# Moving the next stage's V projection into the attention loop of a two-layer encoder

### Which function is being tuned?

```python
def dilated_attention_mixer(h, w_in, w_out, rel_table):
    z = h @ w_in
    qkv = z[..., :B_QKV].reshape(bsz, s, B_N_GROUPS, 3, B_HEADS, B_HEAD_DIM)
    gate = z[..., B_QKV:]
    for gi, (window, dil) in enumerate(B_GROUPS):      # (128,1), (512,4), (2048,16)
        o, lse = dilated_window_group(qkv[:, :, gi, 0], qkv[:, :, gi, 1], qkv[:, :, gi, 2], ...)
    wts = jax.nn.softmax(jnp.stack(lses), axis=0)
    o = jnp.einsum('gbsh,gbshd->bshd', wts, jnp.stack(outs))
    y = o.reshape(bsz, s, B_WIDTH) * jax.nn.silu(gate)
    return y @ w_out
```

### What does the change do?

The V projection is cut into units of up to four key blocks (32 matmuls into one bank and one eviction by ScalarE). The units of stage n+1 are emitted inside the attention of stage n, one per pair, between the exp and the sums: 5 for groups 0 and 1, 8 for group 2. Only the first stage projects its own V. To leave banks 0 and 1 to the projections, the scores alternate between banks 2, 3 and 4, 5, and the sums always use banks 6 and 7. In the first group of each head pair `fin1b` moves from behind K to behind Q, and `fin2` from behind V to behind K. The load of the output weights is emitted ahead of the last `fin1b`, `fin2` and the barrier; it waits for the V tiles whose memory it takes.

```diff
+    def v_units(hp, g):
+        ...
         for t0 in range(0, nt, 4):
-            b = pbank()
-            ...
+            def unit(t0=t0):
+                b = pbank()
+                n = min(4, nt - t0)
+                for tt in range(n):
+                    ...
+                    for k in range(8):
+                        S.op("pe", lambda h, k=k, tt=tt, e0=e0, b=b: h.matmul(
+                            ps[b][:, tt * 128:(tt + 1) * 128],
+                            lhsT=hT[:, k, e0:e0 + 127 * d + 1:d], rhs=wqkv[sl][:, 2, k, :],
+                            start=(k == 0), stop=(k == 7)),
+                             r=[("wqkv", sl, 2)], w=[("ps", b)])
+                S.op("act", lambda h, t0=t0, n=n, b=b: h.activation(
+                    out=vt[g][:, t0:t0 + n, :, 0:64],
+                    in_=ps[b][:, 0:n * 128].rearrange("p (t h c) -> p t h c", t=n, h=2), func=AF.Copy),
+                     r=[("ps", b)], w=[("vt", g)])
+            units.append(unit)
+        return units
...
-    def attn(hp, g):
+    def attn(hp, g, fillers=()):
+        fillers = list(fillers)
...
-            bk = (2, 3) if rot["s"] % 2 == 0 else (0, 1)
+            bk = (2, 3) if rot["s"] % 2 == 0 else (4, 5)
...
-                    ob = 4 + 2 * (bi % 2)
+                    ob = 6
...
             xs_ = EP(p, bks[p])
+            if fillers:
+                fillers.pop(0)()
             PV(p, xs_)
+        for f in fillers:
+            f()
...
-            if g == 0 and hp > 0:
-                proj(hp, g, "qk")
-                fin1b(hp - 1)
-                proj(hp, g, "v")
-                fin2(hp - 1)
-            else:
-                proj(hp, g)
-            if g == 0:
-                gate(hp)
-            attn(hp, g)
-        fin1a(hp)
+        if g == 0 and hp > 0:
+            proj(hp, g, "q")
+            fin1b(hp - 1)
+            proj(hp, g, "k")
+            fin2(hp - 1)
+        else:
+            proj(hp, g, "qkv" if first else "qk")
+        if g == 0:
+            gate(hp)
+        attn(hp, g, v_units(*nxt) if nxt is not None else ())
+        if g == 2:
+            fin1a(hp)
+    S.op("pool", lambda h: h.dma_start(out=wout, in_=T["b_w_out"].ap().rearrange("(k p) n -> p k n", p=128)),
+         w=["wout"] + [("vt", g_) for g_ in range(3)] + [("vtv", g_) for g_ in range(3)], dma="b_wout")
     fin1b(7)
     fin2(7)
     S.barrier()
-    S.op("pool", lambda h: h.dma_start(out=wout, in_=T["b_w_out"].ap().rearrange("(k p) n -> p k n", p=128)),
-         w=["wout"], dma="b_wout")
```

More of the change, by code:

```diff
@@ L564, in make_eb, with proj @@
         S.op("dve", lambda h: h.tensor_copy(out=eb[e][:], in_=ps[b][:, :]), r=[("ps", b)], w=[("eb", e)])
-    def proj(hp, g, part="all"):
+    def proj(hp, g, parts="qkv"):
         sl = (hp * 3 + g) % 2
         d, ntr = GROUPS[g]
-        if part == "v":
-            return projV(hp, g)
-        for blk in range(4):
-            b = pbank()
[L573 to L593, removed]
@@ L595, in projV @@
-    def projV(hp, g):
+        if "q" in parts:
+            for blk in range(4):
+                b = pbank()
+                for k in range(8):
+                    S.op("pe", lambda h, k=k, blk=blk, b=b: h.matmul(ps[b][:, :], lhsT=wqkv[sl][:, 0, k, :],
+                                                                     rhs=hT[:, k, 1024 + blk * 512:1024 + (blk + 1) * 512],
+                                                                     start=(k == 0), stop=(k == 7)),
+                         r=[("wqkv", sl, 0)], w=[("ps", b)])
+                S.op("act", lambda h, blk=blk, b=b: h.activation(out=QT[:, blk * 512:(blk + 1) * 512], in_=ps[b][:, :],
+                                                                 func=AF.Copy, scale=0.125),
+                     r=[("ps", b)], w=[("QT", blk)])
@@ new lines, in proj @@
+        if "k" in parts:
+            kblks = range(8) if g == 2 else range(1, 7)
+            for blk in kblks:
+                b = pbank()
+                for k in range(8):
+                    S.op("pe", lambda h, k=k, blk=blk, b=b: h.matmul(ps[b][:, :], lhsT=wqkv[sl][:, 1, k, :],
+                                                                     rhs=hT[:, k, blk * 512:(blk + 1) * 512],
+                                                                     start=(k == 0), stop=(k == 7)),
+                         r=[("wqkv", sl, 1)], w=[("ps", b)])
+                S.op("dve", lambda h, blk=blk, b=b: h.tensor_copy(out=KT[:, blk * 512:(blk + 1) * 512], in_=ps[b][:, :]),
+                     r=[("ps", b)], w=[("KT", blk)])
@@ L596, in projV @@
+        if "v" in parts:
+            for u in v_units(hp, g):
+                u()
+    def v_units(hp, g):
         sl = (hp * 3 + g) % 2
@@ L599, in projV @@
         nt = d * ntr
+        units = []
         for t0 in range(0, nt, 4):
[L601 to L616, removed]
+            def unit(t0=t0):
+                b = pbank()
+                n = min(4, nt - t0)
+                for tt in range(n):
+                    idx = t0 + tt
+                    r, j = idx // ntr, idx % ntr
+                    e0 = (base + 128 * j) * d + r
+                    for k in range(8):
+                        S.op("pe", lambda h, k=k, tt=tt, e0=e0, b=b: h.matmul(
+                            ps[b][:, tt * 128:(tt + 1) * 128],
+                            lhsT=hT[:, k, e0:e0 + 127 * d + 1:d], rhs=wqkv[sl][:, 2, k, :],
+                            start=(k == 0), stop=(k == 7)),
+                             r=[("wqkv", sl, 2)], w=[("ps", b)])
[5 more added lines that the diff above has]
+        return units
     def gate(hp):
@@ L740, in phase_b @@
     load_w(0, 0)
[L741 to L746, removed]
-            if g == 0 and hp > 0:
-                proj(hp, g, "qk")
-                fin1b(hp - 1)
-                proj(hp, g, "v")
-                fin2(hp - 1)
-            else:
-                proj(hp, g)
-            if g == 0:
-                gate(hp)
-            attn(hp, g)
-        fin1a(hp)
+    seq = [(hp, g) for hp in range(8) for g in range(3)]
+    for n_, (hp, g) in enumerate(seq):
+        nxt = seq[n_ + 1] if n_ + 1 < len(seq) else None
+        if nxt is not None:
+            load_w(*nxt)
+        make_eb(hp, g)
+        first = (n_ == 0)
+        if g == 0 and hp > 0:
[12 more added lines that the diff above has]
+         w=["wout"] + [("vt", g_) for g_ in range(3)] + [("vtv", g_) for g_ in range(3)], dma="b_wout")
     fin1b(7)
```

### What did one profiled run look like?

One profiled execution on the slowest core, in us unless ns is written; L12 is line 12 of the kernel. 1 busy time (PEld: TensorE's weight loads), 2 busy tenths in 40 slices (PEclk: granted clock), 3 DMA queues, 4 the chain that ended last, 5 costly groups with the idle time before them and its releaser, 6 DMA issues.

```text
span 2811.4 us, 42940 instructions; the slowest of 8 cores (2793.2 to 2811.4 us)
## 1 busy us (share of the span) xinstructions
PE 2223.3 (79%) x15710; PEld 1240.5 (44%) x15710; DVE 1122.1 (40%) x1971; ACT 1131.1 (40%) x1894; POOL 660.9 (24%) x392
## 2 busy tenths in 40 slices
PE   2699989899999999535897878978798897978562
PEld 0244444444444444223554645645455554645420
DVE  1245555444554455262333333334334333343421
ACT  1255555555555555362423333233322423333121
POOL 3155444444455554301000000000000000000023
PEclk8699999999999999857788878878898888878786
DMA  9911111121111111165112222211222112220043
GB/s 186 135 46 46 46 46 46 49 53 57 46 45 46 46 46 46 56 210 73 18 18 31 24 32 22 26 26 18 33 24 35 18 18 31 24 32 1 16 126 143
DMA packets 144236, 143.34 MB, mean 51 GB/s; under 512 B 104059, under 2 KB 120590, under 8 KB 142734
## 3 DMA queue, kind: packets, MB, share of 16 engines
q0 software_dynamic: 100992, 40.38, 12.7%
q1 hardware_dynamic: 43038, 100.22, 11.6%
HBM read 155.47 MB, written 25.48 MB: 64 GB/s over the span
## 4 chain that ended last, share of the span: by engine, by line
PE 33%; DMA 7%; DVE 6%; ACT 6%; issue 5%; POOL 1%; SPq 0%; ACTq 0%; DVEq 0%; POOLq 0%
PE ps L585 10%; PE ps L608 7%; PE ps L574 7%; PE ps L684 4%; PE ps L654 2%; ACT b_es L667 2%; DMA b_rdram<-b_r 2%; DVE b_pt L669 2%; PE ps L622 2%; DMA b_rbc<-b_rdram 2%; ACT b_rbc L504 1%; DVE b_scr L705 1%; DVE b_scr L700 1%; DMA b_scr<-x1e_scr 1%; DMA b_rbc<-x1e_scr 1%
## 5 line engine op out<-in xcount | busy, mean ns | idle before, releaser
L260 PE MATMUL ps<-a_win,a_hT 128*128 128x512 bf16 x3072 | 694.2, 386 | 74.7 <-DMA a_win<-a_w_in 39.7
L260 PEld LDWEIGHTS ps<-a_win,a_hT 128*128 128x128 bf16 x3072 | 300.0, 99 | 454.7 <-issue 117.6
L547 POOL DMA_DIRECT2D b_wqkv<-b_w_in x72 | 63.2, 879 | 1254.5 <-PE ps L574 695.5
L669 DVE TENSOR_TENSOR b_pt<-b_es,b_eb 128x512 bf16<-128x512 bf16 x384 | 159.6, 429 | 414.7 <-ACT b_es L667 405.8
L684 PE MATMUL ps<-b_pt,b_vtall 128*65 128x128 bf16 x1536 | 189.4, 287 | 132.4 <-DVE b_pt L669 127.7
L314 DVE SCALAR_TENSOR_TENSOR a_u<-ps,a_bsT,a_u 128x128 bf16<-128x128 f32 x512 | 176.7, 350 | 274.3 <-PE ps L303 220.6
L585 PE MATMUL ps<-b_hT,b_wqkv 128*128 128x512 bf16 x1280 | 280.2, 379 | 0.0
L613 ACT ACTIVATE b_vtall<-ps 128x512 bf16<-128x512 f32 x144 | 84.2, 585 | 453.6 <-PE ps L608 452.8
L667 ACT ACTIVATE b_es<-ps 128x512 bf16<-128x512 f32 x384 | 208.6, 595 | 143.2 <-DVE b_pt L669 90.8
L608 PEld LDWEIGHTS ps<-b_wqkv,b_hT 128*128 128x128 bf16 x4416 | 263.1, 126 | 5.2
L608 PE MATMUL ps<-b_wqkv,b_hT 128*128 128x128 bf16 x4416 | 264.1, 222 | 0.0
(11 more groups left out here) (94 smaller groups left out, 2143.1 us busy)
## 6 DMA issues: line engine op xcount, KB each, us to landing
b_scr<-x1e_scr SPq DMA_DIRECT2D x40, 512.0 KB, 4.4
b_wqkv<-b_w_in POOLq DMA_DIRECT2D x72, 256.0 KB, 4.4
a_xs<-x_in SPq DMA_DIRECT2D x32, 512.0 KB, 4.4
a_ot<-x_in SPq DMA_DIRECT2D x32, 512.0 KB, 6.1
x1e_scr<-a_ot SPq DMA_DIRECT2D x32, 512.0 KB, 3.4
a_win<-a_w_in POOLq DMA_DIRECT2D x12, 1024.0 KB, 61.5
b_rbc<-b_rdram SPq DMA_DIRECT2D x16, 512.0 KB, 5.5
a_wout<-a_w_out POOLq DMA_DIRECT2D x2, 2048.0 KB, 105.2
```

What stands on the lines that cost most here:

```text
L260: S.op("pe", lambda h, k=k, nb=nb, b=b: h.matmul(ps[b][:, :], lhsT=hTi[:, k, :], rhs=w_in[:, k, nb * 512:(nb + 1) * 512], start=(k == 0), ...
L669: S.op("dve", lambda h, hh=hh, x=x, ebh=ebh: h.tensor_tensor(out=pt[x][:].rearrange("p (q c) -> p q c", q=2), in0=es[hh][:].rearrange("p ( ...
```

### How fast was the old version?

| what | value |
|---|---|
| time, median of 2 runs | 2817.1 us (2816.1 to 2818.1) |
| profiled execution: its time, span of the slowest core (7) | 2812.99 us, 2811.4 us |
| TensorE matmul busy, whole span | 2223.3 us (79%) |
| VectorE, ScalarE busy | 1122.1 us (40%), 1131.1 us (40%) |
| mean granted TensorE clock, core 7 | 0.868 of full speed |
| last attention sums end, first output matmul starts | 2646.07 us, 2687.18 us |

### What happened to the run time?

Change in run time: -4.8%.

The changed kernel takes 2685 us, median, against 2820 in the same comparison: a ratio of 0.9522, 95% interval 0.951 to 0.9534. On 2817.1 us that is about 135 us less. Some executions of each kernel ran some per cent slower, with the cores of one die at a lower granted clock; the ratios here leave them out.

The account below looks back on a forecast made before the run. The prediction took TensorE to set attention's pace only in part, waiting mostly for VectorE, and to become the bound where units fill waits. Sum: 2817 - 85 - 12 - 14 = 2706 us, between 2675 and 2748.

Parts of the forecast that it names:

- V in the waits of attention: Attention, before the weighted sums: V units as long as TensorE's waits fill them; about 85 of 132.4 us go.
- The single pair of sum banks costs nothing: Attention, sums in one bank pair: no cost, since the engine emptying it already stands ahead of the next exp products.
- The clock: Q matmuls after attention: filled attention keeps the granted clock up; 12 us counted of a possible 29 us.
- the term of 12 us: Q matmuls after attention: the saving counted for a higher granted clock, 12 us.
- the 111 of the prediction: Whole kernel: the counted savings, 85 us in attention waits, 12 us in Q and 14 us at the end.
- The output weights: End of kernel: loaded from the last sums on, they land inside the final division; about 14 of 41.11 us idle go.
- The rival: Attention: TensorE stays at the lower clock, some 138 units cost 250 us against 146 saved; about 2920 us; slower: 0.03.

### Why was the prediction right, and where its steps were off?

The main cause: TensorE sat idle in two places of every head pair, before the weighted sums of attention (132.4 us in all) and before the gate projection (about 70 us, waiting for the division of the previous heads). The change moves V into the first, which is worth 2.1% when done alone, and begins the division earlier, which is worth 3.1% when done alone; both together gave 4.6%, and the whole change 4.8%, about 135 us. In the trace of core 7 the 24 stages became 120.4 us shorter: 73.5 us less without work on TensorE, and 46.9 us less for the same matmuls, at a granted clock that rose from 0.83 to 0.92. Of TensorE's busy time there, 318 us lay at the lower clock level before and 142 us after. Another 14 us were gained behind the last sums.

**V in the waits of attention: the mechanism was right and the size near.** The forecast was that a unit of V as long as the wait fills it, and that 85 of 132.4 us go. Measured, 132.4 fell to 56.1 us, 76 less. In the fully filled attention of group 1 TensorE is busy for 25.52 of 25.52 us. Of what remains, about 37 us stand in the pairs that get no unit or only the short last one (8 matmuls), and 13 in the first pair of group 0. With V and the division both put back, and the rest of the change kept, the ratio was 0.9977 (0.9954 to 1.0); with the division alone put back it was 0.9766 (0.9733 to 0.9799).

**The single pair of sum banks costs nothing: right, within a few microseconds.** With V and the division put back and only banks 6 and 7 for the sums the kernel was no slower than before (0.9977, with the early load of the weights, some 12 us, in it), and from the third pair of an attention on the waits before the sums were as before. That the accumulation stands ahead of the next exp products on VectorE in any case is the reason that the prediction gave; the runs fit it but do not test it apart.

**The clock: the mechanism was right, the place and the size were off.** The prediction counted 12 us, in the Q matmuls that follow attention. They gained almost nothing there (417 ns each before, 414 after). Only Q behind the fully filled attention of group 1 did (397 to 379 ns); in groups 0 and 2 the last three pairs have no unit, the clock falls again in them, and the Q behind them still starts slow (432 and 421 ns before, 431 and 432 after). The gain came inside attention: the sums went from 189.4 to 142.4 us and the scores from 148.1 to 135.8, at a granted clock that in one head pair rose from between 0.62 and 0.71 to between 0.92 and 1.00, a mix of the two levels, 1.2 and 2.4 GHz, before and nearly 2.4 GHz alone after. Putting matmuls that nobody reads into three such waits of every attention, and moving nothing, already made the kernel about 43 us faster (0.9825 against 0.9977), though there Q got 20 us shorter as well. By the trace the term of 12 us should have been about 47. That run and the trace say what it hangs on: whether TensorE idles in attention. The Trainium skill says the same under "TensorE: Matmul & The Clock Gate", section "What's actually happening": "the default state is throttled, and activity releases the throttle". The traces agree, with 0.67 in the group 1 attention that idles and 1.00 in the one that does not.

**The division: left out of the sum, and worth more than the filling.** The prediction took no time for beginning the division behind Q instead of behind K. Compared before and after, the gate's wait hardly moves, 68.9 to 66.2 us, and looks as if nothing had happened to it. Two things cancel there. V used to run between the start of the division and the gate and covered some 9 us of it in each head pair; moved away, it uncovers that. With V in attention and the division late the gate waits 137.8 us and the ratio is 0.9766. With V in its own stage and the division early the gate waits 8.9 us and the ratio is 0.9665. So filling attention alone gives about 60 us, and with the early load of the weights 66, not the 111 of the prediction; by the ratio that is 2751 us, at the edge of the forecast's range (2748). That the two effects on this wait nearly cancel in the whole change (68.9 and 66.2 us) was luck; the prediction had reasoned about neither.

**The output weights: right, and the size too, though 3 of the 14 us came elsewhere.** TensorE's wait before the output projection fell from 41.11 to 30.17 us, 11 less, and was 40.04 us with the load put back late. The output projection and what follows it took another 3 us less (124.2 to 121.1), for a reason that no run shows. The weights arrive while the last division runs, and that division gets slower beside them: from the end of the last sums to its end took 24.0 us before, 29.9 us in the changed kernel and 23.6 us with the load put back late. One step of it, from the store of the second row of denominators to the issue of its read back, took 2.8, 6.1 and 1.6 us.

The time came out at 2685 us, and 2706 was forecast. On core 7 the waits before the sums gave 9 us less than counted, the clock about 35 more, the end what was counted: about 26 us more than forecast, against 21 in the median. So the number is near in part because one term was too large and another too small. The rival, a TensorE that stays at the lower clock through the filled attention, did not occur: the granted clock there was 0.92 to 1.00. Its price was also misadded: it sets 146 us saved against the loss, where the sum itself has 85 and 14 without the clock's 12, which would make it about 2968 us and not 2920.

### What carries over to other kernels?

List every wait of the engine that sets the pace, with its length, before choosing where movable work goes, and ask of work that is moved what it covered where it stood. Here V of group 0 was taken from in front of the gate, where it left a wait of 9.3 us in each head pair, and put into shorter waits; put back there, with the division early and the rest in attention, it made the kernel about 50 us faster still (2636.5 us; 0.9332 against 0.9522). A wait that is equal before and after a change is not untouched: two parts of the change may cancel in it.

### What did the runs show of the hardware that was not expected?

Matmuls whose results nobody reads made the kernel faster: 1440 of them, 107.5 us of TensorE's time, in waits that were there anyway, made it about 43 us shorter, at a granted clock of 0.91 to 1.00 in attention. With V units in the waits of group 1 the sums of one pair took 0.61 to 0.72 us, where they took 1.03 to 1.06 in most pairs before. The scores show which part is not the clock's: read with a stride of 16 elements (group 2) they took 1.15 us for 8 matmuls both at the lower level before and at the higher one after, with a stride of 4 (group 1) 0.64 us at both; only with a stride of 1 (group 0) did they go from 0.61 to 0.40 us.
